# A decoder layer on eight cores: the last state-space output moved behind the second branch unit, a first memory quarter moved behind it, and the first drive product moved ahead of the first turned powers

## The chip, the cores and the metric

The kernel runs on all 8 cores of one Trainium2 chip, one launch. The metric is the device time of the slowest core in microseconds (us), the median over runs. Every core computes 64 of the 512 tokens; it reads the whole weight stream itself, and the cores do not talk to each other.

## The reference, cut to what matters

One decoder layer: a norm, one wide projection, two token mixers side by side (a sparse attention with top-k keys, and a complex diagonal state-space layer, "S5"), both gated and merged, then a cross-attention into 256 memory tokens, a gated MLP with a short convolution, a last norm. The parts that the change touches are these:

```python
u = rms_norm(x, norm_mix[l])
q, k, v, qi, ki, wi, s_in, g_a, g_b = jnp.split(u @ w_in[l], offsets, axis=-1)
y_a = sparse_attention(q, k, v, qi, ki, wi * idx_w_scale, rel_bias)
y_b = s5_branch(s_in, ...)      # bu = B s_in; x_t = a x_{t-1} + bu_t; y = gelu(C x + D s_in); y * sigmoid(y @ w_glu + b)
z = jax.nn.sigmoid(g_a) * (y_a @ w_branch_a[l]) + jax.nn.sigmoid(g_b) * (y_b @ w_branch_b[l])
x = x + z @ w_out[l]
x = x + cross_attention(rms_norm(x, norm_cross[l]), rms_norm(mem, norm_mem[l]), ...)
```

## The kernel before, in words

**The weight stream.** All weights lie in HBM as one stream of units, in the order in which TensorE (PE) uses them: `s` (8 units, with the state input), then per round one `keys` unit and two `q` units, then per round one `values` and two `ga`, then 16 `gb`, 8 `wa` (the attention branch projection), `glu`, 4 `wb`, 16 `wo`, and later `cq`, `co`, `up`, `down`. Sixteen units `m` (keys and values of the memory) are strewn among `wa` to `wo`. A unit is 128x2048 float32, 1.05 MB; an `m` unit is half of that. SyncE (SP) issues the loads one after the other (L875). A load goes into one of 7 ring slots, and later also into slots in areas that have become free (`open_slots`); ahead of each load SP waits until the unit that had the slot before is used (semaphore `units_done`), or for a named event where an area is opened. SP's list is in order, so one wait holds all loads behind it. Around the change it reads: `m2` (waits for the use of `wa0`), `wa6` and `wa7` (wait for `heads_turned`), `m3` (for `wa1`), `glu` (for `gb15`), `m4` (for `wa2`), `wb0` (for `gelu_done`, since its slot is the S5 area).

**PE's order** is written out by hand. In each stretch a loop runs over units, and a table says which small jobs stand behind which unit: `q_jobs` beside the `keys`/`q` units, `ga_jobs`, `gb_jobs`. `feature_unit` is one unit of 32 matmuls of 64x66 (the profile counts 64 rows for them, since one float32 matmul is recorded twice); `keys_unit` is 18 matmuls of 128x512. `memory_unit` is an `m` unit.

**The S5 branch** works in four quarters q of the states, each through the same steps on four engines. GpSimd (POOL) makes the powers of the poles (`powers`), PE turns them (`s5_turn`, waits for `powers_ready`), ScalarE (ACT) copies them out of PSUM (`s5_tables`), PE multiplies them with the rows before the last 128 tokens (`s5_past`), ACT copies (`s5_past` in ACT's table), POOL sums these into the starting state (`past`). PE makes the drive product (`s5_drive`: input times B), ACT copies it; VectorE (DVE) turns it into the rotating frame (`unturn`), scans (`scan`), turns back (`turn_back`, which signals `states_ready`); PE makes the output (`s5_out`, waits for `states_ready`), DVE adds it (`keep_y`). `s5_drive(0)` needs only the turned input and B. After the fourth quarter come `gelu` (DVE, ACT, DVE: `gelu_done`), the `glu` unit and the `wb` units.

**Side banks.** Small products go into PSUM side banks taken in turn (`places`); `fill` waits until the last content was read. The `wa` units need three of these banks for themselves (`give_up`) and, for their first part, all six heads (`heads_turned`, from DVE's `normalise`).

**The memory tokens** come in four quarters: ACT squares and splits a quarter (`memory` in ACT), DVE sums the squares and makes the low parts (`memory(i)` in DVE: `mem_squares`, `mem_low`), and every `m` weight unit is split by ACT and DVE too (`split_memory(k)`). `memory_unit(0)` on PE, behind `wa3`, needs the gate `gate_b_done`, `memory(0)` and `split_memory(0)`.

Before the change PE ran `s5_out(3)` as the last job of the `gb` stretch, so ahead of `wa0`.

Of the kernel before, what the change touches and what calls it, by code (L numbers as in the profile page):

```python
# [174 lines left out]
def layer(nc, wstream, xt, memt, params, xrows, gfinal, b_re, b_im, c_re, c_im, rel, onehot, strips, out):  # L175
    ctx = ExitStack()
    with ctx:  # L177
# [190 lines left out]
        def _(pe):  # L368
# [97 lines left out]
            def s5_turn(q):  # L466
                def job():
                    pe.wait_ge(sem("powers_ready"), q + 1)
                    for n in range(2):
                        turn(f"powers{q}{n}", pw[:, n, :, :].rearrange("p j t -> p (j t)"), SB)  # L470
                return job

            def s5_past(q):
                def job():
                    pe.wait_ge(sem("s_kept"), QT)
                    for n in range(2):
                        copied(pe, f"powers{q}{n}")
                        b = fill(f"past{q}{n}")
                        for j in range(SB):
                            at = j * P + q * 2 * GC  # L480
                            for h in range(2):
                                r = slice(h * HALF_P, (h + 1) * HALF_P)
                                ins = mm(b[r, j * PRE * 2 * GC:(j + 1) * PRE * 2 * GC], pw_t[:, n, j, r],
                                         s_rows[:, :, at:at + 2 * GC], True, True)
                        ended(ins, f"past{q}{n}")
                return job

            def s5_drive(q):
                def job():
                    copied(pe, "s_in")  # L490
                    r = slice(2 * GC * q, 2 * GC * (q + 1))
                    for n in range(2):
                        copied(pe, ("b_re", "b_im")[n])
                        b = fill(f"drive{q}{n}")
                        for j in range(SB):
                            ins = mm(b[:, j * P:(j + 1) * P], bbt[r, n, j, :], s_in[r, j, :], True, True)
                        ended(ins, f"drive{q}{n}")
                return job
# [52 lines left out]
            def turn_prob(n):  # L551
                def job():
                    kv, s = TILES[n]
                    pe.wait_ge(sem("exp_done"), n + 1)
                    turn(f"prob{n}", biasm[:, kv * SETS + s, :], QT)
                return job

            def weigh(n):
                def job():
                    kv, s = TILES[n]  # L560
                    copied(pe, f"prob{n}")
                    b = fill(f"attn{n}")
                    for j in range(QT):
                        ins = mm(b[:, 0:P], prob_t[:, n % 2, j * P:(j + 1) * P], vt[:, j, kv * P:(kv + 1) * P],
                                 j == 0, j == QT - 1)
                    ended(ins, f"attn{n}")
                return job
# [55 lines left out]
            for u in range(KD // 2):  # L623
                for i in range(2):
                    k = 2 * u + i
# [33 lines left out]
            def q_ready(j):  # L659
                pe.wait_ge(sem("window_ready"), 1)  # L660
                pe.wait_ge(sem("s_kept"), j + 2)

            q_jobs = {0: [turn_s], 1: [turn_b], 3: [s5_turn(0)], 4: [s5_past(0)], 5: [s5_drive(0)], 6: [s5_turn(1)], 10: [s5_past(1)],
                      13: [s5_turn(2)], 14: [s5_out(0)]}
            for k in range(KD):
                if k % 2 == 0:
# [29 lines left out]
            def more_places():  # L696
# [3 lines left out]
            gb_jobs = {0: [spread_mask(0)], 1: [more_places, spread_mask(1), spread_mask(2)], 2: [logits(0), logits(1)], 3: [turn_values],  # L700
                       4: [turn_prob(0), turn_prob(1)], 5: [weigh(0), logits(2)], 6: [weigh(1), logits(3)],
                       7: [turn_prob(2), s5_out(1), s5_drive(2)], 8: [turn_prob(3), weigh(2), logits(4)], 9: [weigh(3), logits(5)],
                       10: [turn_prob(4)], 11: [turn_prob(5), weigh(4), s5_out(2), s5_drive(3)], 12: [weigh(5)], 15: [s5_out(3)]}
            for k in range(KD):
                feature_unit("gb", k, window_at, gb_bank, gb_ready)
                for job in gb_jobs.get(k, ()):
# [23 lines left out]

            for k in range(HEADS):
                feature_unit("wa", k, lambda i: ya[:, i, :], wa_bank, wa_ready)
                if k >= 3 and k % 2 == 1:
                    memory_unit(M_WA + (k - 3) // 2)

# [180 lines left out]
        def _(dve):  # L916
# [248 lines left out]
            def keep_y(q):  # L1165

                b = filled(dve, f"y{q}")
                r = slice(2 * GC * q, 2 * GC * (q + 1))
                dve.wait_ge(sem("skip_ready"), 1)
                read(plus(y[r, :, :], b[r, 0:SB * WIN].rearrange("p (j t) -> p j t", j=SB), y_in[r, :, :]), f"y{q}")  # L1170
# [183 lines left out]
            turn_back(2)  # L1354
            normalise(4)
            keep_y(2)
            normalise(5)
            unturn(3)
            memory(0)
            scan(3)  # L1360
            turn_back(3)
            keep_y(3)
            gelu(0)
            split_memory(0)
            gelu(1)
            split_memory(1)
            memory(1)
# [141 lines left out]
        def _(act):  # L1509
# [90 lines left out]
            def turn_b(_):  # L1600
                for n, name in enumerate(("b_re", "b_im")):
# [1 line left out]
                    read(copy(bbt[:, n, :, :], b[:, :].rearrange("p (j s) -> p j s", j=SB)), name)  # L1603

            highs = UNITS["keys"] + UNITS["values"]
            q_turns = {1: (turn_b, 0), 3: (s5_tables, 0), 4: (s5_past, 0), 5: (s5_drive, 0), 6: (s5_tables, 1), 10: (s5_past, 1),
                       13: (s5_tables, 2)}
            for k in range(KD):
                if k == 3:
# [109 lines left out]
            for j in range(len(PARTS)):  # L1719
                set_used(act, "gb", j)  # L1720
                nc.scalar.activation(part(sig_b, j), features_of(gb_bank, j), ACT.Sigmoid).then_inc(sem("gate_b_done"), 1)
            act.dma_start(gfin, gfinal).then_inc(sem("gfin_in"), 16)
            gelu(0)
            split_memory(0)
            split_memory(1)
            memory(1)
            split_memory(2)
# [408 lines left out]
```

## Time and profile before

| what | us |
|---|---|
| median of 3 runs | 836.15 |
| lowest and highest run | 834.25, 858.47 |
| the profiled execution, device time | 835.4 |
| its span on the slowest core (core 6), first to last instruction | 833.6 |
| spans of all cores | 825.7 to 833.6 |
| busy in the span, PE / DVE / POOL / ACT | 737.1 / 290.7 / 204.9 / 141.1 |

The profile is of one execution. A row of a timeline has the start in us from the span's start, the busy time in us, engine, line, operation, output and input by name, and the count; what stands in brackets is the idle time of the engine just before the row and what ended it. "PEclk" is the clock that PE was granted as a share of full speed (1.00 is 2.4 GHz, 0.50 is 1.2 GHz). "DMA" is the mean busy share of the core's 16 DMA engines.

### The profile page before, as it was taken

How to read it: one execution, taken by the hardware profiler on the slowest of the kernel's cores; microseconds unless marked ns; L12 is line 12 of the kernel's file. 1: busy time of each engine (PE TensorE's matmuls, PEld its weight loads, DVE VectorE, ACT ScalarE, POOL GpSimd, SP SyncE). 2: the span in 40 equal slices, each digit the busy share in tenths (PEclk: the TensorE clock that was granted, in tenths of full speed). 3: DMA queues.
4: the chain of work that ended last, by engine and by line, in shares of the span. 5: the costliest groups of instructions: out<-in, count | busy, mean ns of one | idle time of the engine just before them, and what ended most of it. 6: DMA issues, size and time to landing. Idle time of an engine off the chain costs nothing.

```text
span 833.6 us, 21348 instructions; the slowest of 8 cores (825.7 to 833.6 us)
## 1 busy us (share of the span) xinstructions
PE 737.1 (88%) x9820; PEld 482.4 (58%) x9820; DVE 290.7 (35%) x487; ACT 141.1 (17%) x244; POOL 204.9 (25%) x300
## 2 busy tenths in 40 slices
PE   6998999999899699999886999999999998666665
PEld 4877888678688699989785444444444342111111
DVE  7964227697446834621112304040404042000001
ACT  7821211320133213320001101000000001000000
POOL 0888878956050000000000003030303032000000
PEclk9998999999799888888766999999999999999999
DMA  9958587759999499999999999999999999999994
GB/s 258 327 160 245 207 289 253 265 202 335 320 341 334 157 318 335 320 338 339 331 345 336 340 337 346 343 340 335 339 348 337 334 340 347 341 338 339 345 340 190
DMA packets 42266, 257.06 MB, mean 308 GB/s; under 512 B 4832, under 2 KB 4832, under 8 KB 14400
## 3 DMA queue, kind: packets, MB, share of 16 engines
q1 hardware_dynamic: 40032, 250.85, 88.6%
q10 hardware_dynamic: 2144, 4.85, 2.3%
q8 instruction: 77, 1.26, 0.6%
q14 instruction: 13, 0.11, 0.0%
HBM read 254.37 MB, written 1.18 MB: 307 GB/s over the span
## 4 chain that ended last, share of the span: by engine, by line
PE 43%; DMA 20%; issue 1%; DVE 1%; ACT 0%; DVEq 0%; SPq 0%; ACTq 0%
PE bank L396 43%; DMA s_area<-wstream 16%; DMA keys_area<-wstream 4%; PE bank L432 0%; DVE queries L1443 0%; DVE queries L936 0%; DVE late L1505 0%; DVE small L1432 0%; ACT queries L1798 0%; ACT acc L1759 0%; DVEq L177 0%; DVE acc L926 0%; DVE s_rows L932 0%; DVE small L926 0%; DVE relu L926 0%
## 5 line engine op out<-in xcount | busy, mean ns | idle before, releaser
L1813 POOL TENSOR_TENSOR relu<-queries,par 128x1024 f32<-128x1024 f32 (+1 forms) x6 | 16.2, 2703 | 404.7 <-DVE queries L936 404.7
L1813 POOL TENSOR_TENSOR s_area<-s_area 128x512 f32<-128x512 f32 (+9 forms) x106 | 96.4, 909 | 28.6 <-ACT s_area L1518 20.9
L396 PE MATMUL bank<-ring,acc 128*32 128x512 f32 (+1 forms) x960 | 101.3, 550 | 1.0 <-DMA ring<-wstream 0.9
L396 PEld LDWEIGHTS bank<-window,ring 128*64 128x64 f32 x2816 | 88.3, 141 | 21.4 <-issue 20.5
L396 PE MATMUL bank<-window,ring 128*64 128x66 f32 x2816 | 93.9, 226 | 5.2 <-issue 5.2
L396 PE MATMUL bank<-x_area_parts,ring_parts 128*128 128x256 f32 (+1 forms) x352 | 85.7, 359 | 0.0
L396 PE MATMUL bank<-ring_parts,x_area_parts 128*128 128x512 f32 x224 | 69.7, 419 | 8.3 <-DVE late_parts L1025 8.3
L396 PE MATMUL bank<-s_area,acc 128*32 128x512 f32 (+1 forms) x720 | 73.1, 536 | 2.1 <-DMA s_area<-wstream 1.8
L396 PEld LDWEIGHTS bank<-ring,acc 128*32 128x32 f32 x960 | 41.3, 110 | 53.5 <-issue 45.6
L961 DVE TENSOR_TENSOR ring_parts<-ring,ring_parts 128x1024 fp32r<-128x1024 f32 (+2 forms) x39 | 44.0, 1133 | 62.2 <-ACT ring_parts L1518 62.0
L396 PEld LDWEIGHTS bank<-x_area_parts,ring_parts 128*128 128x128 f32 x352 | 57.9, 208 | 11.0 <-issue 1.7
L1472 DVE TENSOR_SCALAR late<-bank,small 128x512 f32<-128x512 f32 (+1 forms) x6 | 4.2, 706 | 144.8 <-PE bank L396 144.8
L396 PEld LDWEIGHTS bank<-ring_parts,x_area_parts 128*128 128x128 f32 x224 | 44.6, 207 | 17.0 <-issue 8.5
L396 PEld LDWEIGHTS bank<-s_area,acc 128*32 128x32 f32 x720 | 30.4, 110 | 39.6 <-issue 32.8
L1518 ACT ACTIVATE ring_parts<-ring 128x1024 fp32r<-128x1024 f32 (+2 forms) x41 | 36.4, 893 | 83.4 <-DMA ring<-wstream 83.2
L396 PE MATMUL bank<-ring,x_area 128*32 128x512 f32 x272 | 32.7, 598 | 19.3 <-DMA ring<-wstream 19.3
L1418 DVE TENSOR_SCALAR small<-bank 128x3 f32<-128x3 f32 (+1 forms) x2 | 0.3, 160 | 133.5 <-PE bank L396 133.5
L396 PE MATMUL bank<-s_area,x_area 128*32 128x512 f32 x192 | 23.1, 598 | 13.2 <-DMA s_area<-wstream 13.2
L1518 ACT ACTIVATE late<-bank,small 128x512 f32<-128x512 f32 (+1 forms) x12 | 7.8, 652 | 151.4 <-PE bank L396 151.4
L396 PEld LDWEIGHTS bank<-ring,x_area 128*32 128x32 f32 x272 | 7.2, 109 | 44.8 <-DMA ring<-wstream 32.9
L396 PE MATMUL bank<-late_parts,ring_parts 128*128 128x512 f32 x80 | 32.2, 403 | 0.0
L396 PE MATMUL bank<-x_area,acc 128*32 128x512 f32 x264 | 29.7, 592 | 0.0
(270 smaller groups left out, 944.9 us busy)
## 6 DMA issues: line engine op xcount, KB each, us to landing
ring<-wstream SPq DMA_DIRECT2D x108, 1024.0 KB, 19.4
s_area<-wstream SPq DMA_DIRECT2D x52, 1024.0 KB, 27.0
late<-wstream SPq DMA_DIRECT2D x24, 1024.0 KB, 28.4
x_area<-wstream SPq DMA_DIRECT2D x22, 1024.0 KB, 29.9
ring<-wstream SPq DMA_DIRECT2D x23, 512.0 KB, 16.1
keys_area<-wstream SPq DMA_DIRECT2D x11, 1024.0 KB, 30.5
late<-xt SPq DMA_DIRECT2D x16, 256.0 KB, 15.0
ring<-wstream SPq DMA_DIRECT2D x8, 336.0 KB, 9.4
```

The costliest lines, as they stand in the source:

```text
L396: return nc.tensor.matmul(out_, lhs, rhs, start=start, stop=stop)
L961: nc.vector.tensor_tensor(low(u, n), slots[SLOT[u]][:, 0:n], high(u, n).bitcast(F32), ALU.subtract).then_inc(sem("w_lo"), 1)
L1418: read(nc.vector.tensor_scalar(v, b[:, 0:sums], 1.0 / D, EPS, ALU.mult, ALU.add), name)
L1472: nc.vector.tensor_scalar(rows[:, 1, 0:w], banks[1][:, 0:w], small[:, 93:94], None, ALU.mult).then_inc(sem("up_rows1"), 1)
L1518: return nc.scalar.activation(out_, in_, ACT.Copy, scale=scale)
L1813: return nc.gpsimd.tensor_tensor(out_, a, b, op)
```

## The change

Four edits, and in each the same work is done at another place.

1. In the `q` stretch `s5_drive(0)` stands behind `q3`, where `s5_turn(0)` stood; `s5_turn(0)` is behind `q4`, `s5_past(0)` behind `q5`, `s5_turn(1)` behind `q7` instead of `q6`. ACT's table of copies is moved in the same way.
2. `s5_out(3)` on PE is behind `wa1`, no more behind `gb15`.
3. DVE: `unturn(3)` ahead of `normalise(5)`; `scan(3)` and `turn_back(3)` ahead of `memory(0)`; `split_memory(0)` ahead of `keep_y(3)` and `gelu(0)`.
4. ACT: `split_memory(0)` ahead of `gelu(0)`.

```diff
-            q_jobs = {0: [turn_s], 1: [turn_b], 3: [s5_turn(0)], 4: [s5_past(0)], 5: [s5_drive(0)], 6: [s5_turn(1)], 10: [s5_past(1)],
+            q_jobs = {0: [turn_s], 1: [turn_b], 3: [s5_drive(0)], 4: [s5_turn(0)], 5: [s5_past(0)], 7: [s5_turn(1)], 10: [s5_past(1)],
                       13: [s5_turn(2)], 14: [s5_out(0)]}
...
-                       10: [turn_prob(4)], 11: [turn_prob(5), weigh(4), s5_out(2), s5_drive(3)], 12: [weigh(5)], 15: [s5_out(3)]}
+                       10: [turn_prob(4)], 11: [turn_prob(5), weigh(4), s5_out(2), s5_drive(3)], 12: [weigh(5)]}
...
             for k in range(HEADS):
                 feature_unit("wa", k, lambda i: ya[:, i, :], wa_bank, wa_ready)
+                if k == 1:
+                    s5_out(3)()
                 if k >= 3 and k % 2 == 1:
                     memory_unit(M_WA + (k - 3) // 2)
...
             keep_y(2)
+            unturn(3)
             normalise(5)
-            unturn(3)
-            memory(0)
             scan(3)
             turn_back(3)
+            memory(0)
+            split_memory(0)
             keep_y(3)
             gelu(0)
-            split_memory(0)
             gelu(1)
...
-            q_turns = {1: (turn_b, 0), 3: (s5_tables, 0), 4: (s5_past, 0), 5: (s5_drive, 0), 6: (s5_tables, 1), 10: (s5_past, 1),
+            q_turns = {1: (turn_b, 0), 3: (s5_drive, 0), 4: (s5_tables, 0), 5: (s5_past, 0), 7: (s5_tables, 1), 10: (s5_past, 1),
                        13: (s5_tables, 2)}
...
             act.dma_start(gfin, gfinal).then_inc(sem("gfin_in"), 16)
+            split_memory(0)
             gelu(0)
-            split_memory(0)
             split_memory(1)
```

What PE has in a row at the passage from the `gb` to the `wa` units, before (`window` is the input of `gb`, `acc` that of `wa`, and `s_area`, 32x66, is `s5_out(3)`):

```order
L396 MATMUL bank<-window,ring 64x66 x32
L396 MATMUL bank<-window,x_area 64x66 x32
L396 MATMUL bank<-window,late 64x66 x32
L396 MATMUL bank<-s_area 32x66 x8
L396 MATMUL bank<-acc,ring 64x66 x128
L396 MATMUL bank<-x_area_parts,ring_parts 128x256 x12
```

And now:

```order
L396 MATMUL bank<-window,ring 64x66 x32
L396 MATMUL bank<-window,x_area 64x66 x32
L396 MATMUL bank<-window,late 64x66 x32
L396 MATMUL bank<-acc,ring 64x66 x64
L396 MATMUL bank<-s_area 32x66 x8
L396 MATMUL bank<-acc,ring 64x66 x64
L396 MATMUL bank<-x_area_parts,ring_parts 128x256 x12
```

The eight matmuls of the last state output have moved behind 64 matmuls, the units `wa0` and `wa1`.

What DVE has in a row from `keep_y(2)` on (`y<-bank`), before. RECIPROCAL to STREAM_TRANSPOSE is `normalise(5)`, the next three rows `unturn(3)`, TENSOR_REDUCE and the row under it `memory(0)`, L1146 the scan:

```order
L932 TENSOR_TENSOR y<-bank,y_in 32x264
L1302 RECIPROCAL small<-small 128x1
L1305 TENSOR_SCALAR head_out<-bank,small 128x128
L936 STREAM_TRANSPOSE acc<-head_out 128x4x32
L926 TENSOR_TENSOR s_area<-s_area 128x512 x4
L932 TENSOR_TENSOR s_area<-s_area 128x512
L929 TENSOR_TENSOR s_area<-s_area 128x512
L1210 TENSOR_REDUCE mem_norm<-relu 128x256
L1220 SCALAR_TENSOR_TENSOR x_area_parts<-x_area,par,x_area_parts 128x256 x4
L1146 SCALAR_TENSOR_TENSOR s_area<-s5p,state,s_area 128x128 x8
```

And now, where all lines are two further down (L1148 is the scan, L1163 the end of `turn_back`, L963 `split_memory(0)`):

```order
L934 TENSOR_TENSOR y<-bank,y_in 32x264
L928 TENSOR_TENSOR s_area<-s_area 128x512 x4
L934 TENSOR_TENSOR s_area<-s_area 128x512
L931 TENSOR_TENSOR s_area<-s_area 128x512
L1304 RECIPROCAL small<-small 128x1
L1307 TENSOR_SCALAR head_out<-bank,small 128x128
L938 STREAM_TRANSPOSE acc<-head_out 128x4x32
L1148 SCALAR_TENSOR_TENSOR s_area<-s5p,state,s_area 128x128 x8
...
L1163 SCALAR_TENSOR_TENSOR s_area<-s_area 128x264
L1212 TENSOR_REDUCE mem_norm<-relu 128x256
L1222 SCALAR_TENSOR_TENSOR x_area_parts<-x_area,par,x_area_parts 128x256 x4
L963 TENSOR_TENSOR ring_parts<-ring,ring_parts 128x1024
```

The scan has moved ahead of the memory quarter, and `normalise(5)` behind `unturn(3)`.

## Rows read from the trace of the kernel before

**Rows 1.** The page, 40 slices of the span, granted clock and DMA share in tenths

```profile
PEclk9998999999799888888766999999999999999999
DMA  9958587759999499999999999999999999999994
```

**Rows 2.** Spans of three of the eight cores, with the mean granted clock

```profile
core 4: 825.7 us, clock 0.971
...
core 6: 833.6 us, clock 0.938
core 7: 825.9 us, clock 0.947
```

**Rows 3.** SP's queue on cores 4, 7 and 6, the load of `m2` on each

```profile
283.48 0.33 SPq L875 DMA_DIRECT2D ring<-wstream  x1
...
286.24 0.33 SPq L875 DMA_DIRECT2D ring<-wstream  x1
...
290.33 0.33 SPq L875 DMA_DIRECT2D ring<-wstream  x1
```

**Rows 4.** Windows, one stretch on core 4 and core 6: busy times, PEclk, DMA share, GB/s

```profile
300.00:400.00 100.00, 93.44 (x1763) 85.05 (x1761) 36.69 (x51) 22.88 (x33) 0.00 (x0) 0.98 1.00 336
...
300.00:400.00 100.00, 99.81 (x1518) 90.37 (x1520) 33.57 (x45) 22.41 (x31) 0.00 (x0) 0.81 1.00 333
```

**Rows 5.** PE's timeline on core 6, last `gb` unit to the `wa` units

```profile
279.35 0.45 PE L396 MATMUL bank<-window,late 128*64 128x66 f32 x8 [1.42 <-issue]
284.65 1.97 PE L396 MATMUL bank<-s_area 128*32 128x66 f32 x16 [4.85 <-DVE s_area L1161]
286.55 10.02 PE L396 MATMUL bank<-acc,ring 128*64 128x66 f32 x256
```

**Rows 6.** Windows of 2 us on core 6 at the gap: columns as in rows 4

```profile
284.00:286.00 2.00, 1.35 (x13) 1.35 (x14) 0.60 (x2) 0.00 (x0) 0.00 (x0) 0.50 0.03 9
...
292.00:294.00 2.00, 2.00 (x68) 2.00 (x66) 2.00 (x2) 1.42 (x4) 0.00 (x0) 0.84 0.55 186
```

**Rows 7.** DVE's timeline on core 6, from `normalise(5)` to the end of `gelu`

```profile
270.84 0.35 DVE L1305 TENSOR_SCALAR head_out<-bank,small 128x128 f32<-128x128 f32 x1 [4.47 <-PE bank L396]
...
274.84 0.69 DVE L929 TENSOR_TENSOR s_area<-s_area 128x512 f32<-128x512 f32 x1
...
279.18 3.10 DVE L1146 TENSOR_TENSOR_SCAN s_area<-s5p,state,s_area 128x128 f32<-128x128 f32 x8
...
284.17 0.43 DVE L1161 SCALAR_TENSOR_TENSOR s_area<-s_area 128x264 f32<-128x264 f32 x1
...
291.10 0.43 DVE L926 TENSOR_TENSOR gel<-y,gel 128x264 f32<-128x264 f32 x1
```

**Rows 8.** PE's timeline on core 6, first turned powers to the second

```profile
79.44 1.97 PE L432 MATMUL bank<-par,s_area 128*128 128x128 f32 x8 [3.44 <-POOL s_area L1813]
81.06 0.78 PE L396 MATMUL bank<-x_area_parts,ring_parts 128*128 128x512 f32 x1
...
87.36 2.09 PE L396 MATMUL bank<-window,ring 128*64 128x66 f32 x64
...
94.54 0.50 PE L396 MATMUL bank<-x_area_parts,ring_parts 128*128 128x512 f32 x1
...
98.89 2.09 PE L396 MATMUL bank<-window,ring 128*64 128x66 f32 x64
100.91 1.09 PE L432 MATMUL bank<-par,s_area 128*128 128x128 f32 x8
```

**Rows 9.** POOL's timeline on core 6, `powers(1)` and `past(1)`

```profile
82.18 8.46 POOL L1813 TENSOR_TENSOR s_area<-s_area 128x512 f32<-128x512 f32 x6 [2.09 <-ACT s_area L1518]
...
120.65 7.19 POOL L1813 TENSOR_TENSOR s_area<-s_area 128x384 f32<-128x384 f32 x7 [3.11 <-ACT s_area L1518]
```

**Rows 10.** Waits of PE on core 6 in 125 to 210 us

```profile
PE bank L396 <- ACT relu L1635: 0.9, 1, 0.9
PE bank L396 <- DVE acc L1231: 0.4, 1, 0.4
```

**Rows 11.** DVE's timeline on core 6, inside `turns(0)`

```profile
84.11 1.43 DVE L929 TENSOR_TENSOR s_area<-s_area 128x512 f32<-128x512 f32 x1
```

## The prediction

> **What bounds the kernel now.** I read the page's slices first [rows 1]. From slice 15 (about 290 us) to the last but one the DMA engines are in the highest tenth; before, there are slices at 5 to 8, and one at 4, slice 14 (271 to 292 us). So the kernel has two halves: up to about 290 us PE works through the units while the loads wait for slots that PE gives back, and from then on the load stream is what ends last.
>
> That the second half is bound by the stream, and not by PE, is seen in the windows [rows 4]: core 4 had a clock of 0.98 and PE busy for 93.44 of 100 us, core 6 only 0.81 and 99.81, and both moved data at a DMA share of 1.00, 336 and 333 GB/s. The cores give a second test, without any experiment. SP's queue is held at one place, the load of `m2`, which waits for `wa0` to be used. It got past that at 283.48 us on core 4, 286.24 on core 7, 290.33 on core 6 [rows 3]. Their spans are 825.7, 825.9 and 833.6 [rows 2]. From that instant to the end it is 542.2, 539.7 and 543.3 us. The instant differs by 6.85 us over these cores, the rest by 3.6. So the end is the instant at which SP gets past `m2`, plus some 542 us, and I price every edit by what it does to that instant, called R.
>
> What sets R on core 6 [rows 5]: `gb15` ends at 279.80 (279.35 + 0.45). PE then waits 4.85 us for DVE's `turn_back(3)`, runs `s5_out(3)` for 1.9 us and only then `wa0`. In the windows [rows 6] the clock is 0.50 at 284 to 286, so after the idle time the half clock, 1.2 GHz, was granted, and the DMA share is 0.03: the engines had run dry. They are back at 0.55 in 292 to 294. `wa0` took 286.55 to 290.33, 3.78 us, against 2.02 us for a unit of the same shape at full clock (98.89 to 100.91 [rows 8]).
>
> **Part 1, `s5_out(3)` behind `wa1`.** Nothing is removed: the same 8 matmuls, no new DMA. Behind `gb15` PE has `wa0` at once. Its weights are there (before, four units ran without any wait in 10.02 us [rows 5]). It needs the sixth head: before, `normalise(5)` followed its bank at 270.84 [rows 7]; now it stands behind `unturn(3)`, which takes from the end of the head's transpose (within 0.8 us of that row's start) to 275.53 (274.84 + 0.69), 4.0 us. So the head comes at most 4.0 us later, near 275.6, against 279.80 where PE asks: hidden, with 4.2 us of cover.
> R is then 279.80 + 2.02 = 281.82 instead of 290.33: a gain of 8.5 us. Its bounds: if `wa0` were still at half clock, 1.8 less, so 6.7; 8.5 at the other end, as PE cannot do the unit sooner.
>
> **Does the wait come back behind `wa1`?** PE gets to `s5_out(3)` at 279.80 + 2 x 2.02 = 283.84. Before, `states_ready` came at 284.60 (284.17 + 0.43). `memory(0)` took 275.53 to 279.18, 3.65 us, and is now behind it, so 280.95 at the latest; and if `unturn(3)` can use the 4.47 us in which DVE waited for the head [rows 7], up to 4.47 less, 276.5. Either way there are 2.9 to 7.3 us of cover. If the cover were gone, R would not change (`wa0` is past), only `m3` and what follows.
>
> **Edits 3 and 4: the order in DVE and ACT.** `memory(0)` and `split_memory(0)` are needed by `memory_unit(0)`, on PE at 283.84 + 1.0 + 4.0 = 288.9. DVE ends `memory(0)` at 280.95 + 3.65 = 284.6 at the latest, and the split is 1.2 to 1.5 us more (a one-input-pair pass over twice 512 elements by the 0.69 us of [rows 7]): 286.1, hidden by 2.8 us. The wait that matters more is SP's for `gelu_done`, at `wb0`. Before, it came at 291.53, 6.9 us behind the start of `s5_out(3)`. Now it is at most 283.84 + 6.9 = 290.7, so 8.9 us behind R. Ahead of `wb0` SP can issue three `m` units, `wa6`, `wa7` and `glu`: 3 x 0.52 + 3 x 1.05 = 4.7 MB, at 333 GB/s 14.2 us of transfer. Its waits in between, `wa1` and `wa2`, end at R + 2.0 and R + 5.1, also under transfers. So I cost it at nothing; 5.3 us of cover. The four moves inside SP's wait list change no issue of a DMA, only its time.
>
> **Part 2, the drive product first.** At 76.0 PE has used `q3` and waits 3.44 us for POOL's powers [rows 8]. The stall has a tail: the turning takes 1.62 us (79.44 to 81.06) instead of 1.09, and the `keys` unit behind it 6.30 (81.06 to 87.36) instead of 4.35 (94.54 to 98.89), as at half clock. Together 3.44 + 0.53 + 1.95 = 5.9 us. Now `s5_drive(0)` stands there; its inputs were copied before, so PE goes on: 2.0 us of drive, 4.35 of keys, 2.0 of `q4`, and asks for the powers at 84.4, 5 us after POOL has them (79.4). The stall is gone, with 5 us of cover. Bounds: 5.9 if PE is the only limit up to R, 0 if another engine's chain takes over.
> What becomes late: POOL. It may begin `powers(1)` only when ACT has copied `powers(0)`, some 2 us after PE begins to turn (82.18 against 79.44, 2.7), so at 86.5 to 87.1 instead of 82.18: 4.3 to 4.9 later. POOL had 3.11 us of idle time ahead of `past(1)` at 120.65, waiting for a copy whose PE work now comes 5.9 earlier [rows 9]. So from `past(1)` on POOL is at most 1.8 us later than before, while PE asks 5.9 us earlier.
> What I subtract for that: DVE and POOL get in each other's way. A subtraction over 512 elements in `turns(0)`, with `powers(1)` beside it, took 1.43 us [rows 11]; the same with POOL idle 0.69 [rows 7]. DVE's work moves 5.9 us forward against POOL's, so up to 5.9 us more of it lies beside POOL, which costs DVE up to 5.9 x (1 - 0.69 / 1.43) = 3.1 us. PE feels that in the index scores, where it already waited 0.9 and 0.4 us for ACT and DVE [rows 10]. Between 0 and 3.1 I take 1.0, nearer to 0, because most of PE's time there has no wait behind DVE.
> The Trainium skill, "SBUF — State Buffer", section "SBUF: two separate sides", has this as an exclusive lock: an instruction of DVE with two SBUF inputs and one of GpSimd don't share, and the later one stands still until the other is through. By that rule each collision costs a whole rest of an instruction, not a share, which would put the loss at the upper end, 3.1, and the time 2.1 us higher; by the two rows it is a factor of two, and both readings fit them.
>
> **The sum.** 5.9 - 1.0 + 8.5 = 13.4 us. The profiled execution took 835.4 us (span 833.6 and 1.8 around it), so 822.0. The median of the runs is 836.15, 0.75 above the profiled one; I leave that within the range. Slowest core stays the one with the latest `gb15`.
>
> **Rivals.**
> A, only the late part pays: POOL's lateness or DVE's chain takes back the early 5.9. For it: DVE and ACT already end two waits of PE [rows 10]. Against it: no wait for POOL there, and 3.11 us of slack. 835.4 - 8.5 = 826.9; with the lower bound of the late part 828.7.
> B, only the early part pays: the gap moves from `wa0` to `wb0`, because `gelu_done` comes later than 14.2 us behind R. For it: PE, DVE, ACT and DVE follow each other in that chain. Against it: 5.3 us of cover. 835.4 - 4.9 = 830.5.
> C, slower: the clock. Without the two gaps PE runs dense from 76 us on. In 300 to 400 us core 6 was granted 0.81 with PE always busy [rows 4]; if that level began in the first half, where PE is the bound, each microsecond of it would cost 1 / 0.81 - 1 = 0.235 us. From 57 us of it on (13.4 / 0.235) the whole gain is gone; over 100 us it is 23.5, 845.5. Against it: the slices from 3 to 12 [rows 1] are nearly all at 9 before, with PE as dense. The Trainium skill, "TensorE: Matmul & The Clock Gate", section "Seeing it yourself", says that a die goes to 13/16 of the clock when a third core on it runs dense matmuls; core 6's 0.81 is that level, and by that rule the change, which takes idle time from all cores, speaks for C.
> D, more than I say: nothing is lost to DVE, and the `gb15` of core 6, which ended with two idle times of PE's own ("issue", one of 1.42 [rows 5]), ends earlier. 835.4 - 14.4 - 3 = 818.0.
>
> **How the numbers follow.** The forecast 0.62 (its own range 819 to 825), A 0.12, B 0.06, C 0.03, D 0.17. The range of 8 in 10 goes from 817 (inside D) to 828.8 (past A); B, C and the lowest tail are left out. 2% of 836.15 is 16.7 us, about what a measurement of this kernel can tell from no change, so faster by over 2% means under 819.4: nearly all of D and a fifth of the forecast, 0.3. Slower by over 2% is a part of C, 0.02. Within 2% is the rest, 0.68.
>
> **What would show it.** In the changed profile: `s5_drive(0)` directly behind `q3` without an idle time of PE, and no clock of 0.50 near 80 us; PE at `q6` near 93 us instead of 98.89; `wa0` directly behind `gb15`; SP past `m2` near 277 us on the slowest core instead of 290.33; no DMA share near 0 after 277; the rest to the end near 542 us. I am wrong in Part 2 if PE waits for POOL or DVE between 95 and 210; in Part 1 if PE waits ahead of `wa0` or SP stands at `wb0` with the DMA engines dry; in the frame if the rest behind R is far from 542.

## The result, and the profile after it

The changed kernel takes 826.02 us (median of ten runs, lowest 824.28); the kernel before, on the same chip, 835.98. The ratio is 0.9896, with a 95% interval from 0.988 to 0.9913: about 8.7 us less, where 13.4 were forecast (822.0, range 817.0 to 828.8), and within 2%, to which the prediction gave 0.68. Some executions are slow, some per cent longer at a lower granted clock on some cores; ratios and mean spans leave them out and the medians do not, which is why the two medians lie 10.0 us apart. The profiled execution, the fastest of the ten, took 824.28 us, 11.1 less than the profiled one of before.

Spans and clocks of four cores after, which answer to [rows 2]:

```profile
core 4: 818.6 us, clock 0.979
core 5: 822.1 us, clock 0.972
core 6: 820.8 us, clock 0.982
core 7: 817.3 us, clock 0.983
```

The late part first. The page's slices of granted clock and DMA share answer to [rows 1]; the page is that of the slowest core, now core 0 and before core 6. Slice 14, a 4 before, is an 8.

```profile
PEclk9999999999899999999879999999999999999999
DMA  9958886769999899999999999999999999999994
```

On core 6, PE's timeline from the end of `gb15`, and SP's queue over the same stretch, answer to [rows 5] and [rows 3]. Line numbers of the kernel after are two higher than in the rows of before.

```profile
273.45 0.45 PE L396 MATMUL bank<-window,late 128*64 128x66 f32 x8 [1.42 <-issue]
273.74 3.67 PE L396 MATMUL bank<-acc,ring 128*64 128x66 f32 x119
279.75 0.71 PE L396 MATMUL bank<-acc,ring 128*64 128x66 f32 x9 [2.34 <-issue]
280.39 1.97 PE L396 MATMUL bank<-s_area 128*32 128x66 f32 x16
```

```profile
270.44 0.33 SPq L877 DMA_DIRECT2D x_area<-wstream  x1
275.82 0.33 SPq L877 DMA_DIRECT2D ring<-wstream  x1
```

`gb15` ends at 273.90, `wa0` follows at once, and the load of `m2` is issued at 275.82, 1.92 us behind it; before, it was 10.53 behind (290.33 - 279.80), and 11.5 in the mean of the cores. `s5_out(3)` has no wait. PE still has an idle time of 2.34 us inside `wa1`, and a short stretch at half clock behind it (0.50, the second row below); neither leaves the DMA engines idle (share 0.96 in the second row). The windows of core 6, before and after, from 260 us on:

```profile
260.00:300.00 40.00, 32.16 (x680) 30.00 (x678) 28.75 (x58) 13.53 (x22) 0.00 (x0) 0.88 0.68 234
```

```profile
260.00:300.00 40.00, 33.96 (x782) 31.41 (x781) 23.62 (x43) 13.40 (x21) 0.00 (x0) 0.96 0.98 326
...
280.00:282.00 2.00, 2.00 (x24) 1.88 (x22) 0.00 (x0) 0.00 (x0) 0.00 (x0) 0.50 0.96 313
...
300.00:400.00 100.00, 92.10 (x1693) 83.48 (x1690) 36.61 (x51) 22.75 (x33) 0.00 (x0) 0.98 1.00 337
```

The DMA share went from 0.68 to 0.98 over 40 us: 0.32 x 40 = 12.8 us of idle transfer engines became 0.8. The last row answers to [rows 4]: core 6 now has the clock 0.98 that core 4 had before, and still moves only 337 GB/s.

Now the early part. PE's timeline on core 6 answers to [rows 8].

```profile
76.00 2.05 PE L396 MATMUL bank<-s_in,s_area 32*128 32x128 f32 x16
...
84.34 1.09 PE L432 MATMUL bank<-par,s_area 128*128 128x128 f32 x8
...
93.33 2.85 PE L396 MATMUL bank<-window,ring 128*64 128x66 f32 x90
...
129.26 2.09 PE L396 MATMUL bank<-window,ring 128*64 128x66 f32 x64
134.01 1.11 PE L396 MATMUL bank<-s_area 128*32 128x66 f32 x16 [2.66 <-DVE s_area L1163]
```

The stall for POOL's powers is gone, the drive product stands at 76.00, and the unit that began at 98.89 begins at 93.33: 5.56 us are won there. But ahead of `s5_out(0)` there is a wait that the kernel before does not have, 2.66 us for the end of `turn_back(0)`. It stands on all eight cores (2.6 to 3.0 us). PE's waits from 60 to 210 us on core 6, which answers to [rows 10]:

```profile
PE bank L396 <- DVE s_area L1163: 2.7, 1, 2.7
PE bank L396 <- ACT relu L1637: 2.2, 1, 2.2
PE bank L396 <- DVE acc L1233: 0.4, 1, 0.4
```

What made DVE late is in its own timeline. Before:

```profile
122.30 4.72 DVE L926 TENSOR_TENSOR s_area<-s_area 128x512 f32<-128x512 f32 x4
127.06 0.69 DVE L932 TENSOR_TENSOR s_area<-s_area 128x512 f32<-128x512 f32 x1
127.67 0.72 DVE L929 TENSOR_TENSOR s_area<-s_area 128x512 f32<-128x512 f32 x1
128.42 5.63 DVE L1146 TENSOR_TENSOR_SCAN s_area<-s5p,state,s_area 128x128 f32<-128x128 f32 x8
...
135.94 0.43 DVE L1161 SCALAR_TENSOR_TENSOR s_area<-s_area 128x264 f32<-128x264 f32 x1
```

And after:

```profile
116.58 6.12 DVE L928 TENSOR_TENSOR s_area<-s_area 128x512 f32<-128x512 f32 x4
122.73 1.38 DVE L934 TENSOR_TENSOR s_area<-s_area 128x512 f32<-128x512 f32 x1
124.04 1.49 DVE L931 TENSOR_TENSOR s_area<-s_area 128x512 f32<-128x512 f32 x1
125.56 5.56 DVE L1148 TENSOR_TENSOR_SCAN s_area<-s5p,state,s_area 128x128 f32<-128x128 f32 x8
...
133.53 0.43 DVE L1163 SCALAR_TENSOR_TENSOR s_area<-s_area 128x264 f32<-128x264 f32 x1
```

DVE begins `unturn(0)` 5.72 us earlier, but the chain from there to the end of `turn_back(0)` takes 17.4 us (116.58 to 133.96) instead of 14.1 (122.30 to 136.37), since `unturn(0)` alone went from 6.1 to 9.0 us; the scan took as long as before. GpSimd is why, if the two disturb each other. Before, `unturn(0)` lay beside `past(1)`, instructions over 384 elements [rows 9]. Now it begins 5.72 us earlier, while GpSimd still has instructions over 512 elements of `powers(2)`, and it goes through these and the first part of `past(1)` without a gap:

```profile
112.39 14.73 POOL L1815 TENSOR_TENSOR s_area<-s_area 128x512 f32<-128x512 f32 x13
```

And before the change there was little room: PE came to `s5_out(0)` at 137.18, only 0.8 us behind DVE.

```profile
137.18 1.11 PE L396 MATMUL bank<-s_area 128*32 128x66 f32 x16
```

So of the 5.6 us at 93 us, the mean over the cores has 2.7 at `s5_out(0)` (136.40 to 133.73), 1.5 at the end of the index scores, near 170 us (170.12 to 168.59), and 1.9 at the end of `gb15` (276.38 to 274.46).

### The profile page after: what moved, and what is told of

Read it like the earlier page. It is cut to its first block, busy times and chain, and to the rows that moved or that the text cites. A ratio compares the mean times of both kernels' runs of the same rounds, so it can differ in the third digit from the quotient of the medians.

```text
span 822.5 us, 21349 instructions; the slowest of 8 cores (817.2 to 822.5 us)
## 1 busy us (share of the span) xinstructions
PE 718.6 (87%) x9820; PEld 476.6 (58%) x9820; DVE 291.7 (35%) x487; ACT 140.8 (17%) x244; POOL 204.3 (25%) x300
## 3 DMA queue, kind: packets, MB, share of 16 engines
q10 hardware_dynamic: 2144, 4.85, 2.4%
q8 instruction: 77, 1.26, 0.6%
## 4 chain that ended last, share of the span: by engine, by line
PE 66%; DMA 25%; DVE 4%; issue 4%; ACT 1%; DVEq 0%; SPq 0%; ACTq 0%
PE bank L396 65%; DMA s_area<-wstream 16%; DMA ring<-wstream 4%; DMA keys_area<-wstream 4%; DVE s_area L928 1%; PE bank L432 1%; DVE s_area L1148 1%; DVE acc L1233 1%; DMA par<-params 0%; ACT relu L1637 0%; DVE s_area L931 0%; DVE queries L1445 0%; DVE queries L938 0%; DVE late_parts L1027 0%; DVE late L1507 0%
## 5 line engine op out<-in xcount | busy, mean ns | idle before, releaser
L396 PE MATMUL bank<-ring,acc 128*32 128x512 f32 (+1 forms) x960 | 103.0, 551 | 2.9 <-DMA ring<-wstream 2.8
L396 PE MATMUL bank<-x_area_parts,ring_parts 128*128 128x256 f32 (+1 forms) x352 | 80.6, 340 | 0.0
L396 PEld LDWEIGHTS bank<-ring,acc 128*32 128x32 f32 x960 | 46.3, 110 | 51.9 <-issue 38.4
L396 PE MATMUL bank<-ring_parts,x_area_parts 128*128 128x512 f32 x224 | 66.1, 400 | 8.4 <-DVE late_parts L1027 8.3
L963 DVE TENSOR_TENSOR ring_parts<-ring,ring_parts 128x1024 fp32r<-128x1024 f32 (+2 forms) x39 | 43.1, 1110 | 56.1 <-ACT ring_parts L1520 55.9
L396 PEld LDWEIGHTS bank<-x_area_parts,ring_parts 128*128 128x128 f32 x352 | 53.5, 188 | 10.5 <-issue 1.7
L396 PEld LDWEIGHTS bank<-s_area,acc 128*32 128x32 f32 x720 | 33.9, 110 | 37.5 <-issue 26.7
L396 PEld LDWEIGHTS bank<-ring_parts,x_area_parts 128*128 128x128 f32 x224 | 41.4, 192 | 17.2 <-issue 9.2
L396 PE MATMUL bank<-s_area,x_area 128*32 128x512 f32 x192 | 23.1, 598 | 12.8 <-DMA s_area<-wstream 12.8
```

The costliest lines, as they stand in the source:

```text
L396: return nc.tensor.matmul(out_, lhs, rhs, start=start, stop=stop)
L963: nc.vector.tensor_tensor(low(u, n), slots[SLOT[u]][:, 0:n], high(u, n).bitcast(F32), ALU.subtract).then_inc(sem("w_lo"), 1)
```

## The experiments

Two theories stood against each other for the early part. **Theory 1**: DVE and GpSimd slow each other, and this eats the lead; what is given back comes out as time. **Theory 2**: the lead is worth nothing, since the transfers are full from 200 us on. For the late part the question was which edit carries it, and whether all of it is kept.

**Each part alone.** `late_only` is the changed kernel with edit 1 undone, so edits 2 to 4; `early_only` has edit 1 alone. The lines are against the changed kernel.

```diff
 late_only
-            q_jobs = {0: [turn_s], 1: [turn_b], 3: [s5_drive(0)], 4: [s5_turn(0)], 5: [s5_past(0)], 7: [s5_turn(1)], 10: [s5_past(1)],
+            q_jobs = {0: [turn_s], 1: [turn_b], 3: [s5_turn(0)], 4: [s5_past(0)], 5: [s5_drive(0)], 6: [s5_turn(1)], 10: [s5_past(1)],
 early_only
-                       10: [turn_prob(4)], 11: [turn_prob(5), weigh(4), s5_out(2), s5_drive(3)], 12: [weigh(5)]}
+                       10: [turn_prob(4)], 11: [turn_prob(5), weigh(4), s5_out(2), s5_drive(3)], 12: [weigh(5)], 15: [s5_out(3)]}
-                if k == 1:
-                    s5_out(3)()
```

(with ACT's table, and the order of DVE and ACT, to match).

> The changed kernel with edit 1 undone: the drive product stands again behind q5 and the first powers behind q3. Theory (the late part carries the gain, the early part is mostly taken back): SP gets past m2 about 9.4 us earlier than before on the mean of the cores, and the time is 7 to 8.5 us below before, ratio 0.990 to 0.9915, so nearly the whole of the changed kernel's 0.9896. Rival (the two parts add up, each as predicted): 8.5 of 14.4, so some 5 us below before, 0.994. PE waits 3.4 us for POOL near 76 us again, and not for DVE ahead of s5_out(0).

> Before with edit 1 alone. Theory: PE reaches q6 5.9 us earlier but waits some 2.7 us for DVE ahead of s5_out(0) and 1.3 us more for the index scores, so gb15 ends 2 us earlier, and since s5_out(3) still waits for DVE ahead of wa0, SP gets past m2 1 to 2 us earlier: ratio 0.998 to 1.000. Rival (the early part comes through): 4.9 us, ratio 0.994.

On the first chip: late part 838.56 us, ratio 0.9945 (0.9892 to 0.9998); early part 844.2, ratio 1.0025 (0.9986 to 1.0065). The intervals were too wide to choose, so both ran again on a quieter chip, with the kernel before beside them for its trace there.

> The kernel before once more, for its trace beside those of the next three kernels on one chip. All theories: ratio 1 within 0.3%, the second memory quarter's load about 11.5 us behind the end of the second branch unit, and between 200 and 300 us about 30.1 MB moved (a mean over the cores of rate times stretch), against 33 MB in the changed kernel.

> Edits 1 and 5 alone (the drive product first). Theory 1 (the time follows the bytes moved by 300 us, and most of what the early part moves forward is given back between 140 and 200 us): about 0.5 MB more than the kernel before by 300 us, which at 0.338 MB per us is 1.5 us; ratio 0.997 to 0.999. Theory 2 (the early part is worth its 5.5 us and the noise of the first chip hid it): ratio 0.993 to 0.995. Theory 3 (it costs time): ratio above 1.001.

> Edits 2, 3 and 4 alone (the output product in the second head unit, with the new order of the vector and scalar engines). Theory 1 (the dry stretch of the transfers behind the second branch unit was worth its bytes): about 2.5 to 3 MB more than the kernel before by 300 us, which is 7.5 to 9 us; ratio 0.989 to 0.991. Theory 2 (part of it is given back behind 300 us, as the first chip's 0.9945 seemed to say): ratio 0.993 to 0.996 at the same bytes by 300 us.

(Edit "5" in these texts is the part of edit 1 in ACT's table.) The kernel before: ratio 1.0003 (0.9992 to 1.0014). Early part alone: 838.28 us, ratio 0.9999 (0.9984 to 1.0013), nothing. Late part alone: 830.49 us, ratio 0.9903 (0.9887 to 0.9919), 8.1 us. By 300 us the early part alone had moved 0.4 MB more than the kernel before (rate times stretch, mean of the cores) and the late part alone 2.3 MB more, somewhat less than the 2.5 to 3 expected. PE's waits up to 210 us on core 0 of the early part:

```profile
PE bank L396 <- DVE s_area L1161: 3.1, 1, 3.1
PE bank L396 <- ACT relu L1635: 2.1, 1, 2.1
```

and of the late part, where the stall of before stands as it did:

```profile
PE bank L432 <- POOL s_area L1815: 3.8, 1, 3.8
```

**Which edit carries the late part.** `pe_move_only` has edit 2 alone (the output product behind `wa1`), `dve_order_only` edits 3 and 4 alone. Against the changed kernel, both also have edit 1 undone; the lines below are the rest of the difference (ACT's order goes with DVE's):

```diff
 pe_move_only, DVE
-            unturn(3)
             normalise(5)
+            unturn(3)
+            memory(0)
             scan(3)
             turn_back(3)
-            memory(0)
-            split_memory(0)
             keep_y(3)
             gelu(0)
+            split_memory(0)
 dve_order_only, PE: s5_out(3) at gb15, as before
```

> Edit 2 alone: s5_out(3) behind wa1, the order in DVE and ACT and the early stretch as before. Theory: wa0 still starts directly behind gb15, so SP gets past m2 as early as with all late edits; but states_ready comes at 284.6, so PE waits up to 1.5 us ahead of s5_out(3) behind wa1, gelu_done is later by as much plus the split, near 292, and with it wb0: ratio within 0.002 of late_only. Rival (the DVE order is what makes it): SP stands at wb0, the DMA engines run dry for some us, ratio 0.995 or more.

> The kernel before with only the new order of the vector engine and the scalar engine around the last state (the unturning ahead of the normalising, the first memory quarter behind the scan and the turning back); the output product stays at the end of the second branch unit. Theory (the late part is the move on the tensor engine, which takes the product out of the way of the first memory quarter's release): the wait of 5.7 us ahead of the last output product shrinks by the 4.3 us that the memory quarter no longer takes ahead of it, to about 1.5 us, and the second quarter's load moves forward by 2 to 5 us; ratio 0.994 to 0.999. Rival (the order of the vector engine alone gives the late part): the load moves forward by 8 us or more, ratio 0.987 to 0.992.

Edit 2 alone: 839.38 us, ratio 0.9927 (0.9872 to 0.9981) on the first chip, beside 0.9945 for edits 2 to 4 there: no difference within these wide intervals. The load of `m2` came 1.9 us behind `gb15` with edit 2 alone and 2.1 with edits 2 to 4. Ahead of `s5_out(3)` PE waited for DVE on three of the eight cores, 1.28 us at most, as expected, and the DMA engines did not run dry: 2.4 us of idle time between 200 and 300 us. Edits 3 and 4 alone: 834.66 us, ratio 0.9942 (0.9919 to 0.9965), 4.9 us. PE on its core 0:

```profile
279.78 1.11 PE L396 MATMUL bank<-s_area 128*32 128x66 f32 x16 [1.48 <-DVE s_area L1161]
284.94 1.27 PE L396 MATMUL bank<-acc,ring 128*64 128x66 f32 x36 [3.21 <-DVE y L932]
```

The wait ahead of `s5_out(3)`, 6.4 us in the mean of the cores in the kernel before, is 1.5 here, as expected, but another came up inside the `wa` units: it ends with `keep_y(3)`, which DVE now reaches only behind `memory(0)` and `split_memory(0)`. So the new DVE order without the move is worth a little over half of the late part, the move without the new order, within the intervals, as much as both.

**The early part given room.** `unturn_early` (run again as `unturn_again`) puts `unturn(0)` on DVE directly behind `turns(0)`, some 31 us earlier; `both_early` moves `s5_out(0)` one feature group later on PE as well.

```diff
+            unturn(0)
...
-            unturn(0)
 both_early, PE as well
-                      13: [s5_turn(2)], 14: [s5_out(0)]}
+                      13: [s5_turn(2)], 15: [s5_out(0)]}
```

> The changed kernel with DVE's unturn(0) directly behind turns(0), ahead of the splits of the keys units 4 to 7, at about 84 us, where DVE is idle and the drive product is already copied. Theory (what takes the early part back is unturn(0) beside POOL's powers(2), at 116 to 125 us): states_ready for the first quarter comes at least 6 us earlier, PE's wait of 2.7 us ahead of s5_out(0) is gone, gb15 ends 2 to 3 us earlier than in the changed kernel, and the time falls by 1 to 3 us against it, ratio to before 0.986 to 0.9885. Rival (the load stream is full from 200 us on, so nothing before it counts): 0.9896 again, with PE waiting for weights.

> The changed kernel once more, so that the runs beside it have it on their own chip. Both theories (the early part is eaten by operations of the vector engine and GpSimd that now lie beside each other; the early part is kept but worth nothing because the transfers are full from 200 us on) expect the same here: a ratio to the kernel before of 0.986 to 0.992, about 3 us of wait of the tensor engine ahead of the first output product (by the state area on the vector engine), and the second memory quarter's load issued about 2 us behind the last branch-b unit's end.

> The changed kernel with the first output state taken apart directly behind its turned powers, beside the changed kernel on one chip. Theory 1 (what the early part lost to the shared time of the vector engine and GpSimd comes back as time): the wait of 3 us ahead of the first output product goes and the run ends 2 to 3 us earlier than the changed kernel. Theory 2 (from 200 us on the transfers have no idle stretch left, so an earlier arrival there is not passed on): the wait goes as well, the second branch unit ends about 1 us earlier, and the time differs from the changed kernel by under 1 us.

> As the run before, and the first output product one feature group later on the tensor engine, so that the ReLU has more lead. Theory 1: another 0.5 to 1 us earlier, since the waits for the ReLU (1.8 us in the changed kernel) fall to about 0.5; 822 to 823 us where the changed kernel has 826. Theory 2: the waits fall as expected, and the time stays within 1 us of the changed kernel.

`unturn_early` on the first chip: 829.44 us, ratio 0.9873 (0.9819 to 0.9927). On a third chip: the changed kernel 829.47 us, ratio 0.9888 (0.9868 to 0.9907); `unturn_again` 828.95, 0.9869 (0.9847 to 0.989); `both_early` 828.38, 0.9871 (0.985 to 0.9892). The wait ahead of `s5_out(0)` is gone on every core, but the intervals of the three overlap, so the device time alone does not tell them apart. The time of the slowest core is the noisiest reading; the mean of the eight spans over the runs is 825.9 us, 823.7 and 823.8, with a spread between runs of 0.7 to 1.2. That is 2.1 us less, with a standard error of 0.6: in the span, theory 1's size. Its path was not seen, though. `unturn_again` is 2.3 us ahead of the changed kernel at `s5_out(0)`, 1.2 at the end of the index scores and only 0.6 at the end of `gb15`, which is what theory 2 said of `gb15`, and where the expectation of `unturn_early` had 2 to 3. So where the 2.1 us come from stays open for `unturn_again`; `both_early` is 1.9 us ahead at `gb15`. Theory 1's last step missed, since the waits for the ReLU did not fall; they were 2.6 us in the mean of `both_early`, 2.2 in that of `unturn_again`, 1.8 in the changed kernel. DVE on core 2 of `unturn_again`:

```profile
80.88 2.49 DVE L928 TENSOR_TENSOR s_area<-s_area 128x512 f32<-128x512 f32 x4
83.40 0.69 DVE L931 TENSOR_TENSOR s_area<-s_area 128x512 f32<-128x512 f32 x1
...
84.73 3.48 DVE L928 TENSOR_TENSOR s_area<-s_area 128x512 f32<-128x512 f32 x4
88.25 1.43 DVE L934 TENSOR_TENSOR s_area<-s_area 128x512 f32<-128x512 f32 x1
...
115.88 9.54 DVE L1148 TENSOR_TENSOR_SCAN s_area<-s5p,state,s_area 128x128 f32<-128x128 f32 x8
```

Moving `unturn(0)` away did not undo the slowing, it moved it: the scan that now lies where `unturn(0)` lay takes 9.54 us instead of 5.56.

**GpSimd held back.** `pool_held` keeps POOL out of the way: it waits for the first output state before it begins `powers(2)`.

```diff
+            pool.wait_ge(sem("states_ready"), 1)
```

> The changed kernel with GpSimd held ahead of its powers of the third state until the first output state is ready, so that nothing of GpSimd lies beside the unturning and the scan on the vector engine. Theory 1 (the shared time of the two engines made the unturning 9 us where it takes 4 alone): the four plus two operations take 4.0 to 4.5 us together, and the wait of 3 us ahead of the first output product goes or falls below 0.5 us; the third state's powers end about 13 us later, and what that costs there is open. Theory 2 (the unturning is slow for another reason, such as the matmuls' reads): it stays at 8 to 9 us.

847.09 us, ratio 1.0088 (1.0061 to 1.0115). DVE on core 2, over the same operations as above:

```profile
115.31 2.62 DVE L928 TENSOR_TENSOR s_area<-s_area 128x512 f32<-128x512 f32 x4
117.96 0.69 DVE L934 TENSOR_TENSOR s_area<-s_area 128x512 f32<-128x512 f32 x1
118.57 0.69 DVE L931 TENSOR_TENSOR s_area<-s_area 128x512 f32<-128x512 f32 x1
119.29 3.12 DVE L1148 TENSOR_TENSOR_SCAN s_area<-s5p,state,s_area 128x128 f32<-128x128 f32 x8
...
124.29 0.43 DVE L1163 SCALAR_TENSOR_TENSOR s_area<-s_area 128x264 f32<-128x264 f32 x1
```

With GpSimd idle, `unturn(0)` takes 4.0 us and not 9.0, the scan 3.12 and not 5.56, the whole chain 9.4 us (115.31 to 124.72) and not 17.4. The wait ahead of `s5_out(0)` is gone, and not only because PE comes later: the chain ends 6.6 us before the 131.35 at which PE stood ready in the changed kernel (134.01 - 2.66, core 6). PE's matmuls went on beside `unturn(0)` and the scan, up to 123.4, so what slowed these is GpSimd's work and not the matmuls. GpSimd's own timeline on core 2, alone now; the 13 instructions are six of `powers(2)` over 512 elements and seven over 384:

```profile
124.80 12.55 POOL L1815 TENSOR_TENSOR s_area<-s_area 128x512 f32<-128x512 f32 x13 [12.70 <-DVE s_area L1163]
...
137.72 4.99 POOL L1815 TENSOR_TENSOR s_area<-s_area 128x384 f32<-128x384 f32 x7
```

What the edit costs is GpSimd's lateness, nearly the same on every core (PE's waits on core 2):

```profile
PE bank L432 <- POOL s_area L1815: 8.9, 1, 8.9
```

Cores 6 and 7 have something else on top, their clock. From 140 to 300 us (core 5, then core 6):

```profile
140.00:300.00 160.00, 145.56 (x2921) 120.71 (x2917) 107.48 (x216) 42.03 (x76) 67.44 (x129) 0.97 0.88 293
...
140.00:300.00 160.00, 157.59 (x2775) 131.17 (x2775) 98.71 (x205) 37.35 (x68) 68.21 (x130) 0.80 0.78 269
```

On cores 6 and 7 `gb15` ends at 296.5 and 292.5 us and the spans are 846.0 and 842.0, against 283.8 and 833.5 in the mean of the other six. In seven of the eight runs of this kernel some cores lie near 845 us, so the device time of 847.09 is that of such cores, and not of GpSimd's lateness alone.

The other six cores bear on theory 2. Their `gb15` ends at 283.8 us, where the same six of the changed kernel (`after_again`) have 274.7: 9.0 us later for 8.9 of added wait. The spans are 833.5 and 824.8, 8.8 us apart. The two kernels ran on different chips; the kernel before has a mean span of 833.8 on the one and 833.9 on the other. So a delay of the first half is passed on whole to the end, however full the transfers are later. For a lead this is argued and not shown.

**One account for all of them.** For each kernel, the idle time of the DMA engines up to 300 us: length of a window times (1 - DMA share), summed over windows from 0 to 300, mean of eight cores. Beside it the mean of the eight spans over the runs (for the first two rows, of the profiled execution). Differences are to the kernel before of the first row in the second, and to `before_again` in all others; `after_again`, `unturn_again` and `both_early` ran on another chip than `before_again`.

| kernel | `gb15` ends | `m2` issued | DMA idle 0-200, 200-300 | idle, difference | mean span, difference |
|---|---|---|---|---|---|
| before, chip of the result | 276.4 | 287.9 | 42.7, 11.4 | | 830.1 |
| after, the same chip | 274.5 | 276.4 | 41.3, 1.8 | -11.0 | 819.9, -10.2 |
| before_again | 276.7 | 287.7 | 40.7, 10.0 | | 833.8 |
| early_only_again | 275.6 | 286.8 | 40.5, 10.4 | +0.2 | 833.4, -0.4 |
| late_only_again | 277.2 | 279.1 | 41.1, 2.7 | -6.9 | 826.4, -7.4 |
| after_again | 274.9 | 276.8 | 40.0, 2.1 | -8.6 | 825.9, -7.9 |
| unturn_again | 274.3 | 276.2 | 39.1, 2.5 | -9.1 | 823.7, -10.1 |
| both_early | 273.0 | 274.9 | 37.9, 1.3 | -11.5 | 823.8, -10.0 |
| pool_held, all cores | 286.5 | 288.6 | 50.8, 4.0 | +4.1 | 836.9, +3.1 |

From 300 to 800 us the idle time is 0.5 to 1.0 us in every one of them. The span follows the idle time of the transfer engines within 1.5 us in each row. Not in the table are `dve_order_only`, where two cores of the profiled execution had a mean clock of 0.91, and the first chip, which has no trace of the kernel before. Among the four kernels there the agreement is looser: against `early_only` the idle time is 8.7, 4.6 and 10.6 us less in `late_only`, `pe_move_only` and `unturn_early`, the mean span 6.2, 6.7 and 10.2.

## Why the prediction was right or wrong, point by point

- **The frame** (the second half is bound by the stream) held: the share is 1.00 from 300 us on in every kernel here. The rule made of it, end = R + 542, held only roughly. On one chip the rest behind R was 545.7 us in the kernel before and in the early part alone, and 548.0 in the late part alone (547.9 in the whole change on another chip; on the chip of the result 542.2 before and 543.5 after). So where R moves because the dry stretch goes, 1.3 to 2.3 us of it are not passed on; that stretch was not wholly without transfers. R moved by 8.6 us in the late part alone, the idle time by 6.9, the mean span by 7.4.
- **Part 1** was right in mechanism and about right in size. `m2` is issued 1.9 us behind `gb15`, where 2.02 was said, and `s5_out(3)` does not wait. Priced at 8.5 us (6.7 to 8.5), the late part alone gave 8.1 (6.8 to 9.5 by the interval). That the size came out so well is in part luck: the sum was made on core 6, whose wait ahead of `s5_out(3)` was 4.85 us where the mean was 6.4, and the 2.3 us that are not passed on go the other way.
- **Edits 3 and 4 at nothing**: right beside edit 2, as far as the first chip tells (0.9927 without them, 0.9945 with them). Alone they would have given 4.9 us, a gain that edit 2 already contains. On core 6 the load of `wb0` is issued 9.3 us behind R (285.16), where 8.9 was said.
- **Part 2, the stall**: right up to 93 us. POOL was in time and 5.56 of the 5.9 us were there.
- **Part 2, what is subtracted** is the step that failed. The text named the right cause, DVE and POOL in each other's way, bounded it by 0 and 3.1, and took 1.0 "nearer to 0, because most of PE's time there has no wait behind DVE". DVE's chain became 3.3 us longer, the upper end. And it stood on the path: `s5_out(0)` had 0.8 us of cover in the kernel before, a number that the trace gives and that the working never asked for. With the wait of 2.7 us and 1.3 more for the ReLU (0.54 to 1.84 in the mean), 4.0 us were lost where 1.0 was taken off. Priced at 4.9, the early part gave 0.1 us alone (-1.1 to 1.3); in the presence of the late part, 0.9888 against 0.9903, 1.3 us from two chips, which the intervals do not separate from nothing, and in the mean span 0.4 to 0.5, with `gb15` 1.1 to 2.4 us earlier. Alone, even that is not passed on, since PE then waits for `turn_back(3)`: `m2` is issued 0.9 us earlier.
- **The rule of the Trainium skill** ("SBUF — State Buffer", section "SBUF: two separate sides": the later of two such instructions stands still until the other is through) was set aside for the mild value. In the size of the loss the runs agree with it. A subtraction of `unturn(0)` takes 0.66 us alone (2.62 / 4) and 1.53 beside GpSimd (6.12 / 4), 0.87 more. That is between one whole instruction of GpSimd over 384 elements (4.99 / 7 = 0.71) and one over 512 ((12.55 - 4.99) / 6 = 1.26), and both kinds lay beside it. That the two never overlap is not shown: GpSimd's 13 instructions and DVE's six subtractions are 12.55 + 4.0 = 16.5 us of work alone and lay within 14.73 us. The upper end was the one to take.
- **The rivals.** The measured 826.0 lies inside the range, but outside the forecast's own 819 to 825, and A (826.9, chance 0.12) describes best what happened: only the late part pays, though the early one left something. B and D did not come. C did not either: the clock rose, from 0.938 on core 6 [rows 2] to 0.982, in the profile after. Its mechanism is real, as cores 6 and 7 of `pool_held` show, but its price was too high: some 150 us at 0.81 in the first half cost them 9 to 13 us, 0.06 to 0.09 per us and not 0.235. That a die goes to 13/16 of the clock when a third core on it is dense (the Trainium skill, "TensorE: Matmul & The Clock Gate", section "Seeing it yourself") would have spoken for C; here the gap ahead of `wa0` is gone on all cores and the mean clocks are 0.972 to 0.985. The traces have this level on pairs of cores rather than on a whole die: in the kernel before, 300 to 400 us, cores 6 and 7 have 0.81 and cores 4 and 5 0.98.
- **The slowest core.** The sum was made on core 6, whose `gb15` was the latest of eight, 279.80 us, against a mean of 276.4. In the profile after, it ended at 273.90, and core 5 was latest, with 277.24; the longest span was that of core 0, 822.5 us, with core 5 at 822.1. That part of the profiled pair's 11.1 us is chance between executions, as the medians show.

A version that is a little better than both kernels is `unturn_again` or `both_early`: 0.987 to the kernel before, and 2.1 us below the changed kernel in mean span; in device time, 0.5 and 1.1 us of the medians, the difference stays within the intervals.

## What to carry to other kernels

Before a chain on one engine is counted as won, look up for each consumer how long its input had been ready: the cover of 0.8 us ahead of `s5_out(0)` decided this case, not the 5 us ahead of the removed stall. Work of DVE that moves onto a busy stretch of GpSimd is priced at its contended time, here up to 2.3 times its time alone for subtractions and 1.8 to 3 times for the scan. And in a kernel that ends with a full stream, the idle time of the transfer engines up to the point where they are full is the account to keep, good here to 1.5 us in the table and to 2.5 on the first chip; the instant of one issue overstates a gain where the stretch was not wholly dry.

## What the runs showed of the hardware that was not expected

- The loss between DVE and GpSimd is one-sided. GpSimd's 13 instructions took 12.55 us alone and 14.73 beside `unturn(0)` and the first of the scan, 2.2 more; DVE's six subtractions lost 5.0 us in the same time. In the scan, eight instructions took 3.12 us alone, 5.56 beside the later work of GpSimd (384 elements and short sums) and 9.54 where `powers(2)` lay beside them.
- The lower clock between 300 and 400 us, 0.81 on core 6 before, was on a PE that waits for the stream in either case: busy for 99.81 us of 100 at 0.81 and for 92.10 at 0.98, with 333 and 337 GB/s moved. There it cost nothing that the transfers show. What brings it is open. It lay behind the dry stretch on six of eight cores in the kernel before and on all eight in `before_again` and `early_only_again`, but on none in `early_only`, which has the dry stretch too, and on two in `late_only_again`, which has none.
- The 0.81 level came to cores in pairs (0 and 1, 2 and 3, 4 and 5, 6 and 7) in every trace here, for 100 to 160 us at a time.
- Bringing work forward by 5.6 us and holding it back by 8.9 us at nearly the same place are not mirror images: the delay came through whole (between two chips), the lead by a third (1.9 us at `gb15`), because at each later place another engine's chain was the next to be waited for: DVE's, then the ReLU's on ScalarE.
